# Hybrid layer step: attention heads in pairs on two tiles of the array, level products made in place during the attention

## The edit

Two heads of the attention go through one turn, 20 turns in all. Their scores are products over 64 rows each, on two row tiles of the array and into two banks, and their products with the values are issued alternately on two column tiles. The scale of B's queries is put into the evacuation of the projection. The level products are made in place in one tensor per group, differences, exponentials and products in turns 12 to 21 of the attention loop; the level products on TensorE take each head's 64 rows as a tile of their own, without zeros. The key rows are transposed in the unit before the loop and stored ahead of the first softmax, since they share memory with the probabilities. The picks go in two halves instead of three banks, and the first weights of the output projection are split after the last chunk.

```diff
--- before.py
+++ after.py
...
     with ExitStack() as over:
         w_h, w_l = [], []
...
     ident = sb(ctx, "ident", [P, P])
     ones = sb(ctx, "ones", [P, P])
...
+                bias = sb(part, "bias", [P, 4, 512])
                 cv_rows = sb(part, "cv_rows", [P, 2, HA * DA])
-                bias = sb(part, "bias", [P, 2, 512])
-                prob = sb(part, "prob", [P, 4, 512])
-                prob_T = sb(part, "prob_T", [P, 2, 512])
+                probs = sb(part, "probs", [P, 6, 512])
...
+
+    ck_rows, k_rows = bias[:, 2:4, :], probs[:, 0:TT + 1, :]
     ob_sqs = (sq[:, 0, 0:TOK], sq[:, 1, 0:TOK], xn[:, 1, :], xn[:, 2, :])
     last_rows = proj[0:HA, N_PROJ - 2:N_PROJ, :].rearrange("p a t -> p (a t)")
...
-        sp.wait_ge(pairs_done, 15)
+        sp.wait_ge(pairs_done, 10)
...
         store_rows(v_rows, av_prompt, av_sample)
+        pool.wait_ge(rows_out[0], 5)
+        pool.wait_ge(rows_out[1], 5)
+        store_rows(k_rows, ak_prompt, ak_sample)
         for h in range(2, HA):
-
...
+
+        pool.wait_ge(o_copied, TURNS)
+        pool.wait_ge(stored, 16 * 4)
         pool.dma_start(spare, resid_dram).then_inc(resid_back, 16)
-        pool.wait_ge(rows_out[0], 14)
-        store_rows(k_rows, ak_prompt, ak_sample)
-        pool.wait_ge(stored, 16 * 4)
...
+        copy_rows(6)
+        copy_rows(8)
         gate_logs()
-        copy_rows(6)
+        copy_rows(G_CK)
...
-        def copy_o(n):
-            h, c = n // 5, n % 5
-            b = h % 2 * DA
-            act.wait_ge(o_done, n + 1)
-            act.activation(proj[b:b + DA, T_Q + h // 2, frames_back(c)], ps[b:b + DA, 7, 0:width(c)],
-                           ACT.Copy).then_inc(o_copied, 1)
...
+        def copy_o(t):
+            act.wait_ge(o_done, t + 1)
+            act.activation(proj[:, T_Q + t // 5, frames_back(t % 5)], ps[:, 7, 0:width(t % 5)], ACT.Copy)\
+                .then_inc(o_copied, 1)
+
+        def exp_level(g, group):
+            cols = group_cols(LEVELS[group])
+            z = lev[g][:, LEVELS[group][0]:LEVELS[group][-1] + 1, cols]
+            act.wait_ge(lev_diff, 3 * g + group + 1)
+            act.activation(z, z, ACT.Exp, scale=1.0 / 16).then_inc(lev_exp, 1)
...
+        for t in range(TURNS + 3):
+            if t >= 3:
+                copy_o(t - 3)
+            for e in range(2):
+                if 1 <= t <= TURNS:
+                    exp_scores(2 * t - 2 + e)
+                if 2 <= t <= TURNS + 1:
+                    copy_probT(2 * t - 4 + e)
...
-
-        copy_lone_q(0)
-        copy_rows(LATE)
-        copy_rows(LATE + 1)
-        for n in range(2):
-            act.wait_ge(kd_diff, n + 1)
-            act.activation(kd[:, n, :], kd[:, n, :], ACT.Exp, scale=1.0 / 16).then_inc(kd_exp, 1)
-        for l in range(7):
-            cols = slice(0, SEQ if l < 2 else TOK)
-            act.wait_ge(lev_diff, 2 * (l + 1))
-            act.activation(lev[:, :, l, cols], lev[:, :, l, cols], ACT.Exp, scale=1.0 / 16).then_inc(lev_exp, 1)
-            for g in (LATE + 2 + l, LATE + 9):
-                if g < LATE + 9 or l == 6:
+            if t == 7:
+                for g in range(2):
+                    act.wait_ge(kd_diff, g + 1)
+                    act.activation(kd[:, g, :], kd[:, g, :], ACT.Exp, scale=1.0 / 16).then_inc(kd_exp, 1)
+            if 13 <= t < 16:
+                exp_level(0, t - 13)
+            if 17 <= t < 20:
+                exp_level(1, t - 17)
+            if t == TURNS:
+                copy_rows(G_VB)
+                copy_rows(G_VB + 1)
+            if t == TURNS + 1:
+                for g in range(G_VB + 2, G_END):
                     copy_rows(g)
 
...
-            if m == 13:
-
-                act.wait_ge(pairs_done, 15)
-                split_hi(U_OUT, 0, 0)
             if m in (11, 12):
                 square_ob(m - 11)
         square_ob(2)
         square_ob(3)
+        act.wait_ge(pairs_done, 20)
+        split_hi(U_OUT, 0, 0)
...
+        def early_rows(first):
+            for g in range(first, first + 5):
+                if g >= 2:
+                    pe.wait_ge(rows_out[g % 2], (g - 2) // 2 + 1)
+                turn_rows(g)
+
         def gates():
+            pe.wait_ge(qk_norm, 10)
+            early_rows(G_K)
             pe.wait_ge(lr_ready, 1)
-            pe.wait_ge(rows_out[0], 3)
-            pe.wait_ge(rows_out[1], 2)
+            pe.wait_ge(rows_out[0], 5)
+            pe.wait_ge(rows_out[1], 5)
             for n in range(2):
                 mean_of(sum_ps(n), lr, gate_w[:, n * P:(n + 1) * P]).then_inc(gate_done, 1)
...
-        def scores(n):
-            h, c = n // 5, n % 5
-            b, M = h % 2 * DA, width(c)
-            if n >= 2:
-                pe.wait_ge(score_read, n - 1)
-            q = proj[b:b + DA, T_Q + h // 2, frames_back(c)]
-            k = proj[b:b + DA, T_K + h // 2, :]
-            if c < TT:
-                ins = pe.matmul(ps[0:M, 4 + n % 2, 0:keys(n)], q, k[:, 0:keys(n)], start=True, stop=True)
-            else:
-                pe.matmul(ps[0:M, 4 + n % 2, 0:PAST], q, ck_T[b:b + DA, h // 2, :], start=True, stop=True)
-                ins = pe.matmul(ps[0:M, 4 + n % 2, PAST:PAST + DEC], q, k[:, SEQ:TOK], start=True, stop=True)
-            ins.then_inc(score_done, 1)
+        def scores(t):
+
+            hp, c = t // 5, t % 5
+            M = width(c)
+            parts = ((k_tiles(hp), 0, keys(2 * t)),) if c < TT else (
+                (ck_T[:, hp, :], 0, PAST), (proj[:, T_K + hp, SEQ:TOK], PAST, DEC))
+            for k, at, nk in parts:
+                for e in range(2):
+                    n, rows = 2 * t + e, slice(e * DA, (e + 1) * DA)
+                    if at == 0 and n >= 2:
+                        pe.wait_ge(score_read, n - 1)
+                    ins = pe.matmul(ps[0:M, 4 + e, at:at + nk], proj[rows, T_Q + hp, frames_back(c)],
+                                    k[rows, 0:nk], start=True, stop=True)
+                    if at + nk == keys(n):
+                        ins.then_inc(score_done, 1)
+
+        def k_tiles(hp):
+            return proj[:, T_K + hp, :]
...
-        def values(n):
-            h, c = n // 5, n % 5
-            b, M = h % 2 * DA, width(c)
-            pe.wait_ge(probT_ready, n + 1)
-            if n >= 1:
-                pe.wait_ge(o_copied, n)
-            tiles = key_tiles(n)
+        def values(t):
+
+            hp, c = t // 5, t % 5
+            M = width(c)
+            pe.wait_ge(probT_ready, 2 * t + 2)
+            if t >= 1:
+                pe.wait_ge(o_copied, t)
+            tiles = key_tiles(2 * t)
             for j, w in tiles:
                 rows = v_rows[0:w, j, :] if c < TT else (cv_rows[:, j, :] if j < 2 else v_rows[0:w, TT, :])
-                ins = pe.matmul(ps[b:b + DA, 7, 0:M], rows[:, h * DA:(h + 1) * DA],
-                                prob_T[0:w, n % 2, j * M:(j + 1) * M], start=(j == 0), stop=(j == len(tiles) - 1))
+                for e in range(2):
+                    h = 2 * hp + e
+                    ins = pe.matmul(ps[e * DA:(e + 1) * DA, 7, 0:M], rows[:, h * DA:(h + 1) * DA],
+                                    prob_T[0:w, e, j * M:(j + 1) * M], start=(j == 0), stop=(j == len(tiles) - 1))
             ins.then_inc(o_done, 1)
...
+        pe.wait_ge(rows_out[0], 6)
+        pe.wait_ge(rows_out[1], 6)
+        for t in range(TURNS + 2):
+            steps = list(range(64 * t // TURNS, 64 * (t + 1) // TURNS)) if t < TURNS else []
+            if t >= 2:
+                turn(2 * t - 4)
+                if t < TURNS:
+                    project_step(steps.pop(0))
+                elif t == TURNS:
+                    pe.wait_ge(slot_free[0], tile0(U_OUT) // 2)
+                    turn_rows(G_VB)
+                turn(2 * t - 3)
+            if t < TURNS:
                 scores(t)
-                project_step(steps[0])
-            if 3 <= t < 5 * HA + 3:
-                turn(t - 3)
-            for j in steps[1:]:
+                project_step(steps.pop(0))
+                project_step(steps.pop(0))
+            elif t == TURNS:
+                turn_rows(G_VB + 1)
+            else:
+                pe.wait_ge(slot_free[1], tile0(U_OUT) // 2)
+                turn_rows(G_VB + 2)
+                turn_rows(G_VB + 3)
+                pe.wait_ge(rows_out[0], 7)
+                turn_rows(G_VB + 4)
+            if t >= 2:
+                values(t - 2)
+            for j in steps:
                 project_step(j)
...
+        def pairs(d):
+
+
+            g, c = d // 5, d % 5
+            M = width(c)
+            if c == 0:
+                pe.wait_ge(lev_ready[g], 1)
+            for half in range(2):
+
+                if d:
+                    pe.wait_ge(picked, 2 * d - 1 + half)
+                for n in range(4 * half + (0 if c < TT or half else 2), 4 * half + 4):
+                    for b in range(2):
+                        rows = slice(b * DKB, (b + 1) * DKB)
```

(213 more changed lines are left out.)

181 lines of the change are left out of this document (39 added, 142 removed).

## What the kernel has to compute

```python
def ab_project(xn, w_in, q_g, k_g, gate_w, gate_b):
    ...
    h = xn @ w_in
    ...
    qb = qb.reshape(B, T, N_HEADS_B, HEAD_K_B) * (HEAD_K_B ** -0.5)
    ...
def attend(q, k, v, bias, valid=None):
    s = jnp.einsum('bqhd,bkhd->bhqk', q, k).astype(jnp.float32) * (HEAD_DIM_A ** -0.5)
    s = s + bias.astype(jnp.float32)[None]
    ...
    p = jax.nn.softmax(s, axis=-1).astype(v.dtype)
    return jnp.einsum('bhqk,bkhd->bqhd', p, v)

def gla_chunk(S, inp):
    """S_t = diag(a_t) S_{t-1} + k_t^T v_t ;  o_t = q_t S_t."""
    ...
    b = jnp.cumsum(la, axis=1)
    diff = b[:, :, None] - b[:, None, :]
    decay = jnp.exp(jnp.where(causal[None, :, :, None, None], diff, -jnp.inf))
    attn = jnp.einsum('bihd,bjhd,bijhd->bhij', q, k, decay)
    o = jnp.einsum('bhij,bjhv->bihv', attn, v) + jnp.einsum('bihd,bhdv->bihv', q * jnp.exp(b), S)
    ...
    S_new = jnp.exp(b_last)[..., None] * S + jnp.einsum(
        'bjhd,bjhv->bhdv', k * jnp.exp(b_last[:, None] - b), v)
    return S_new, o
```

## The kernel as it stood

| | |
|---|---|
| time, median of 3 runs | 1464.96 us (1463.9 to 1465.55) |
| profiled execution, its own time | 1469.65 us |
| its span | 1467.9 us |
| TensorE matmul busy | 1416.7 us (97%) |
| VectorE busy | 744.1 us (51%) |
| ScalarE busy | 503.4 us (34%) |
| GpSimd busy | 80.1 us (5%) |
| share of TensorE in the chain that ended last | 86% |

### Profiler output for the unedited kernel

The page is one execution under the profiler, slowest core; times in us unless marked ns, Lnnn a source line. Parts: engine busy times, 40 slices in busy tenths (PEclk is TensorE's granted clock), DMA queues, the critical chain, the costliest instruction groups (busy, mean ns, idle before and its releaser), DMA issues.

```text
span 1467.9 us, 25862 instructions
## 1 busy us (share of the span) xinstructions
PE 1416.7 (97%) x10648; PEld 1346.8 (92%) x10648; DVE 744.1 (51%) x1037; ACT 503.4 (34%) x824; POOL 80.1 (5%) x107
## 2 busy tenths in 40 slices
PE   6999999699999999999999999997999999999998
PEld 5999777576999999999999899995999999999998
DVE  6693543776454433434333888996454433434322
ACT  4323443533333312213222553445443312213212
POOL 5101001100200000000002000000200000000000
PEclk9999999788999999999999999999999999999999
DMA  5423200121223222232322111100223222222321
GB/s 161 148 87 101 74 16 15 61 89 36 86 87 87 86 87 86 89 88 82 105 73 82 58 33 55 57 29 7 87 87 87 86 86 87 88 88 82 104 76 54
DMA packets 104651, 112.94 MB, mean 77 GB/s; under 512 B 3343, under 2 KB 102266, under 8 KB 104315
## 3 DMA queue, kind: packets, MB, share of 16 engines
q1 hardware_dynamic: 102459, 101.43, 21.9%
q0 software_dynamic: 2048, 10.36, 2.0%
q10 hardware_dynamic: 64, 0.02, 0.0%
HBM read 104.58 MB, written 7.21 MB: 76 GB/s over the span
## 4 chain that ended last, share of the span: by engine, by line
PE 86%; DVE 8%; ACT 4%; issue 1%; DMA 1%; POOL 0%; SPq 0%; ACTq 0%; DVEq 0%; POOLq 0%
PE ps L942 68%; PE ps L1237 4%; PE ps L1039 3%; PE ps L1081 2%; PE ps L927 2%; PE ps L1053 2%; DVE rstd L1419 1%; ACT w_h L539 1%; DVE w_l L1330 1%; PE ps L1068 1%; PE ps L1145 1%; ACT xn L864 1%; DVE pair L1587 1%; DMA x_rows<-in_x_sample 1%; PE ps L1160 0%
## 5 line engine op out<-in xcount | busy, mean ns | idle before, releaser
L942 PE MATMUL ps<-x_h,w_h 128*128 128x272 f32 x1280 | 269.0, 291 | 10.1 <-DVE x_l L1359 7.2
L1330 DVE TENSOR_TENSOR w_l<-w_raw,w_h 128x2048 fp32r<-128x2048 f32 x92 | 211.8, 2302 | 107.6 <-ACT w_h L539 107.5
L942 PE MATMUL ps<-x_l,w_h 128*128 128x272 f32 x1280 | 265.6, 289 | 0.0
L942 PE MATMUL ps<-x_h,w_l 128*128 128x272 f32 x1280 | 264.6, 288 | 0.0
L539 ACT ACTIVATE w_h<-w_raw 128x2048 fp32r<-128x2048 f32 x92 | 175.3, 1906 | 238.8 <-PE ps L942 238.8
L942 PEld LDWEIGHTS ps<-x_h,w_h 128*128 128x128 f32 x1280 | 201.7, 189 | 15.1 <-DVE x_l L1359 9.4
L942 PE MATMUL ps<-xf_l,w_h 128*128 128x272 f32 x1024 | 212.7, 288 | 0.0
L942 PE MATMUL ps<-xf_h,w_h 128*128 128x272 f32 x1024 | 212.0, 288 | 0.0
L942 PE MATMUL ps<-xf_h,w_l 128*128 128x272 f32 x1024 | 211.5, 288 | 0.0
L942 PEld LDWEIGHTS ps<-x_h,w_l 128*128 128x128 f32 x1280 | 201.3, 189 | 0.0
L942 PEld LDWEIGHTS ps<-x_l,w_h 128*128 128x128 f32 x1280 | 200.9, 188 | 0.0
(11 more groups left out here) (249 smaller groups left out, 1736.4 us busy)
## 6 DMA issues: line engine op xcount, KB each, us to landing
w_raw<-in_w_ffn_up SPq DMA_DIRECT2D x32, 1024.0 KB, 5.5
w_raw<-in_w_ffn_down SPq DMA_DIRECT2D x32, 1024.0 KB, 4.8
w_raw<-in_w_in_ab SPq DMA_DIRECT2D x12, 1024.0 KB, 5.4
w_raw<-in_c_w_pw SPq DMA_DIRECT2D x12, 1024.0 KB, 5.2
w_raw<-in_w_out_ab SPq DMA_DIRECT2D x4, 1024.0 KB, 5.4
resid_scratch<-resid POOLq DMA_DIRECT2D x1, 2176.0 KB, 8.1
resid<-resid_scratch POOLq DMA_DIRECT2D x1, 2176.0 KB, 8.9
x_rows<-in_x_prompt SPq DMA_DIRECT2D x4, 512.0 KB, 5.7
```

Of the source, the lines that this page charges most:

```text
L942: ins = pe.matmul(ps[:, 2 * m + t, 0:HALF], a[s][:, k, w], b[:, k, t * HALF:(t + 1) * HALF], start=(k == 0 and q == 0), stop=(k == KT - 1 ...
L1330: dve.tensor_tensor(w_l[s][:], w_raw[:, s], w_h[s][:].bitcast(F32), ALU.subtract).then_inc(w_lo, 1)
```

## Measured

The edit saved 2.3% of the run time.

The kernel takes 1431.81 us after the change (median, 1431.38 to 1433.47), against 1465.26 us for the kernel before in the same runs: a ratio of 0.9773, 95% interval 0.9756 to 0.9790. The profiled span went from 1467.9 to 1429.7 us.

What follows compares the result with a forecast made beforehand. TensorE was taken to set the attention loop's pace; -16 - 18 + 4 + 6 - 6 + 2 = -28 us gave 1437 us, 8 times in 10 between 1420 and 1453, with 0.91 for faster.

Steps and rivals of the forecast that it cites:

- The loop, forecast at 16 us less: Attention loop: two heads on two tiles; full overlap 24 us off, but partial score overlap and waits leave 16 us less.
- each f32 product is two instructions on the same tile: Attention scores: two instructions per f32 product on one tile, so two heads' scores overlap only in part; within the 16 us.
- 12.2 us per pair: Attention loop: estimated scores and value products of two heads, from 3.2 and 2.9 us per head.
- The crowding of VectorE, forecast at 4 us more: Last ten loop turns: 56 level operations, 24 us, join about 2.5 us softmax per turn; some overflow, plus 4 us.
- The stretch between loop and chunks, forecast at 18 us less: Attention's last copies to first picks, 20.5 us: level work moves into the attention, a transposition and clear remain; minus 18 us.
- The start, forecast at 6 us more: Before the loop: key rows turned there and the wait for their store ahead of the first softmax; plus 6 us.
- The chunks, forecast at 6 us less: Gated attention chunks: 14 query products between picks are lost; minus 6 us.
- The end, forecast at 2 us more: Behind the last chunk: the first split of the output weights moves there; plus 2 us.
- The slower outcome of 1475 us: Tiles don't overlap, VectorE holds second-half turns by 3 us, start waits 10 us: about 1475 us; chance of slower 0.06.

## Afterwards

### Why the prediction was right about the time, with several of its terms off

**The main cause.** The change made the kernel 33.5 us faster for two reasons of like size. In the attention loop two heads run on two tiles of the array for the price of one: a pair takes 24.9 us where two heads took 30.5 us, and the loop is 22.5 us shorter. With the second head's scores made to wait for the first's, a pair took 29.0 us and the kernel 1449.3 us, 17.5 us more. With the values of one head issued ahead of the other's, a pair took 26.3 us and the kernel 1437.0 us, though some four instructions still overlapped. The other reason is the stretch between loop and first pick, which fell by 19.5 us, from 31.2 to 11.6 us: the preparation of the gated attention now runs within the loop. With level differences, exponentials and products put behind the loop again, the stretch was 25.0 us and the kernel took 1446.0 us.

**The loop, forecast at 16 us less, was 22.5 us less.** The step that failed was that each f32 product is two instructions on the same tile, so the scores would overlap only in part. Four instructions for two heads take 0.70 us, as two for one head did, and a pair's scores take 3.6 us of the chain in place of 7.1 us. With the values in the order of heads some four instructions still ran beside those of the other tile; that a score's two fit into this is my reading, the 0.70 us is what was measured. The Trainium skill's "TensorEngine Tiling (Array Packing)" says under Key Properties that different tiles can execute weight loads and matmuls in parallel; the trace agrees (0.70 us for one head and for two). The sum that the 16 us were taken from was small as well: scores and values were estimated at 12.2 us per pair and stood for 13.7 us on the chain, 7.0 us after the change. Of these 6.8 us the pair kept 5.6 us. The projection steps gave another 1.0 us per pair (96 instructions busy for 14.9 us in place of 15.9 us; a step right behind scores takes 0.95 us, one behind another step 0.75 us, and there are half as many turns), and waits for ScalarE's exponential and copy took the rest.

**The crowding of VectorE, forecast at 4 us more, did not come.** The forecast had the level work make some turns of the loop overflow. With it put behind the loop, the time from the last pair's first scores to the loop's end was 23.0 us, and 23.1 us with it in the loop. VectorE was busy 21.5 of 24.9 us in the last pair, with the level work in it, and still had room.

**The stretch between loop and chunks, forecast at 18 us less, was 14.9 us less.** The forecast meant the stretch from the attention's last copy to the first picks, in which the level work stood; it went from 19.5 to 4.7 us. The step was right in kind and 3 us too large. Level work put behind the loop accounts for 13.4 us; what the key rows and query copies that also left the stretch are worth was not measured. The other 4.7 us of the 19.5 us are the attention's last blocks, 11.6 us behind the loop's end before and 7.0 us after, which the forecast did not count.

**The start, forecast at 6 us more, was 4.5 us more.** The key rows are now transposed ahead of the loop, and the forecast also had the first softmax wait for their store. The chain shows the transpositions and copies ahead of the gate products; no wait for the store stands on it. The size is not firm: in two other traces in which the code up to the loop is the same, the loop began 2.7 us later, at 156.1 us.

**The chunks, forecast at 6 us less, were 1.2 us more.** This step had the wrong sign. It counted the query products that leave VectorE and took TensorE's speed as given. Instead the granted clock was 0.50 (1.2 GHz) from 265 us to the last chunk, having fallen where TensorE waited for the first picks; before the change it stood at 1.00 (2.4 GHz) in five of the ten stretches of 5 us from 300 to 350 us and between 0.50 and 0.92 in the others. At half clock TensorE sets the pace, 5.4 to 6.2 us per chunk. The doubled number of level products is not the reason: a chunk's 32 take 2.06 us at full and 3.4 to 3.7 us at half clock, and the 16 before took 2.00 and 3.73 us. When the waits were filled and the Silu left out, the clock held until 284 us, a chunk took 3.5 us at it, all ten 39.8 us in place of 52.2 us, and the kernel took 1418.1 us. So the loss in the chunks is the clock's in the main, and some 14 us hang on it, up to 3.3 us of them the Silu's own time on ScalarE.

What exactly brings the clock down and keeps it there stays open. A wait of TensorE comes before the fall in three kernels: it was busy for 2.2 us from 259 to 264 us after the change, not at all from 256 to 266 us with the levels behind the loop, and for 0.9 us from 273 to 276 us with products over the whole array added in every chunk. But with the waits filled and the Silu left out the clock fell after 7.67 of 7.70 us busy. Nor does the same wait always bring it down: ahead of the loop TensorE was busy 0.14 us from 142 to 143 us both with the values in the order of heads and with the levels behind the loop, in the same code up to there. In the first the clock then fell and was 0.53 on the mean from 144 to 150 us; in the second it stayed at 1.00. A single trace is thus weak evidence on the clock. The added products did not bring it back (1439.1 us), nor did level products over all 128 rows (1459.4 us), while the kernel before was back at 1.00 from 325 to 335 us. The Trainium skill's "TensorE: Matmul & The Clock Gate" says in Part 1 that "the default state is throttled, and activity releases the throttle". The falls after a wait agree with that; the stretches at 0.50 with 5.00 of 5 us busy do not.

**The end, forecast at 2 us more, was 0.8 us more:** the split of the output weights (1.81 and 2.29 us) does stand on the chain behind the last chunk.

**That the time came within 6 us of the forecast is in part luck.** The loop (6.5 us), the attention's last blocks (4.7 us), the crowding that did not come (4 us), the start and the end (2.7 us) gave more than forecast; the chunks (7.2 us) and the level work (3 us) took most of that back. The slower outcome of 1475 us does not come out of its own terms: ten turns held by 3 us and a start of 10 us, with no gain from the tiles and the rest of the sum kept, make 18 us more than before, 1483 us. Neither of the two came.

### What to carry to other kernels

Two f32 products over 64 rows each, issued next to each other on the two row tiles and into two banks, cost here what one costs (0.70 us); look for work that uses half the rows and pair it, and check by the count on a row of the chain whose duration stays. Move preparation that only waits on other engines into a loop that TensorE fills. Then read the granted clock of the stretch that follows: here part of the gain went back at half clock, and products added later did not recover it. Look at the clock in more than one trace before giving it a cause.

### What the hardware showed that I had not expected

With sixteen value products in the order of heads, some four instructions of the second column tile still ran beside those of the first: 1.51 us, not 2.04 us. In the block of the sample frames none did (1.15 us). A clock of 0.50 can last for 50 us, from 265 to 315 us, with TensorE busy 5.00 of 5 us in most of the stretches. And the same code with the same wait, ahead of the loop, lost its clock in two traces and kept it in others, which moved the loop's start from about 153 to 156.1 us.
